# Gated linear attention spread over its projection's stream, and the first projection units moved into the residuals

## The edit

- `GLA_IN_ORDER` sorts the units of `gla_in` by heads: for head h first q, then k, then the two units of v; the eight gate units stay last.
- The steps of stage (7) and of stage (8) become steps with slot numbers in stage (6), as the attention has them in `attn_in`: head h starts at slot 48 + 28 h. The log gates' steps move to slots 24 to 94, in one piece for two key tiles and both directions (1088 columns in place of 544).
- The sums of squares are added up on POOL, so that one product per head takes the place of four. The root and its reciprocal are made per head in place of once for all four.
- `pe_low_rank` is gone. Its first part is done in `pe_first_unit` with split operands (six products of 48 rows per slot, by `wlr_high` and `wlr_low`, which ACT and DVE make at slots 100 and 102 of `attn_in`); its second part is `pe_up`, two products per slot at slots 11 to 18 of `gla_in`.
- `pe_first_unit` does unit 0 of `attn_in` and of `gla_in` inside the residual before it, slot by slot as `ah` and `al` come. The weight splits that these slots free (six on ACT, six on DVE) stand between the residual's own steps.
- The operands of `gla_out` are made slot by slot while the last unit of `gla_in` runs; its first two units wait for the last two evictions (`before`).
- Buffers move: `ex`, `F`, `kend3`, `sc3` to the place of `araw` (free by then), so that `ah` and `al` stay intact under the attention.

The core of the diff:

```diff
+GLA_IN_ORDER = [0, 4, 8, 9, 1, 5, 10, 11, 2, 6, 12, 13, 3, 7, 14, 15] + list(range(16, 24))
+A3, A3_GAP = 48, 28
...
+    yield from pe_up(k)
+    yield from pe_gla(k)
...
+def pe_first_unit(k, name, stage, i0, low_rank=False):
+    pe, s0 = k.pe, 8 * k.unit[name]
...
+    for q in range(8):
+        for kt in (2 * q, 2 * q + 1):
+            pe_sum(k, i0 + kt, T2, kt == 0, kt == KT - 1)
+        pe.wait_ge(k["operand_made"], 8 * stage + q + 1)
+        if low_rank:
+            for kt in (2 * q, 2 * q + 1):
+                for i, (w, a) in enumerate(((k.wlr_high, k.ah), (k.wlr_high, k.al), (k.wlr_low, k.ah))):
+                    m = pe.e.matmul(k.b(5, p=48), w[:, kt, :], a[:, kt, :], start=kt == 0 and i == 0,
...
+        pe_products(k, s0 + q, lambda j: k.b(j), lambda kt: k.ah[:, kt, 0:T2], lambda kt: k.al[:, kt, 0:T2],
+                    (2 * q, 2 * q + 1), lambda j, i: q == 0 and i == 0, lambda j, i: q == 7 and i == 1)
...
+    for h in range(4):
+        a = A3 + A3_GAP * h
+        steps += [(a + 7 + j, tokens, (h, j)) for j in range(3)] + [(a + 19 + c, scores, (h, c)) for c in range(5)]
+        steps += [(a + 29 + i, outs, (h, i)) for i in range(4)] + [(a + 37, summed, (h,))]
...
-    pe_residual(k, 48, T2)
+    pe_first_unit(k, "attn_in", 3, 48)
...
-    pe_residual(k, 64, T2)
-    pe_low_rank(k)
+    pe_first_unit(k, "gla_in", 5, 64, True)
     pe_project(k, "gla_in", 5)
-    run(pe_gla(k))
-    pe_to_y(k, k.unit["gla_out"], T2, 6, 2)
+    pe_to_y(k, k.unit["gla_out"], T2, 6, 2, "gla_in_evicted")
...
+        if u is not None and kt % 2 and kt >= 5:
+            act_split(k, 8 * u + (kt - 5) // 2 + RING)
...
+        a, x = A3 + A3_GAP * h, 24 + 16 * h
+        steps += [(x + 1, exponents, (h,)), (x + 3, logs, (h,))]
+        steps += [(a, front, (h, 0)), (a + 2, front, (h, 1))] + [(a + 8 + j, tokens, (h, j)) for j in range(3)]
+        steps += [(a + 25, placed, (h,))] + [(a + 30 + i, squares, (h, i)) for i in range(4)] + [(a + 38, root, (h,))]
+    steps += [(8 * (17 + p) + 1, lambda p: act_gate3(k, p), (p,)) for p in range(7)]
+    steps += [(185 + q, lambda q: act_high3(k, q), (q,)) for q in range(7)]
...
+            if u is not None and kt >= 5:
+                dve_split(k, 8 * u + (kt - 5) // 2 + RING)
...
+        steps += [(a + 3, keys, (h,)), (a + 4, ended, (h, 0)), (a + 7, ended, (h, 1))]
+        steps += [(a + 8 + c, queries, (h, c)) for c in range(5)] + [(a + 27, masked, (h,))]
+        steps += [(a + 31 + i, taken, (h, i)) for i in range(4)] + [(a + 40, recip, (h,))]
+        steps += [(a + 42 + i // 2, normed, (h, i)) for i in range(4)]
...
+        done = pool.step(pool.e.tensor_tensor(sq[:, 2 * j, :], sq[:, 2 * j, :], sq[:, 2 * j + 1, :], ALU.add))
```

More of the change, by code:

```diff
@@ L715, in pe_merge, with pe_to_y @@
                         lambda j, i: q == 3 and i == 1)
-def pe_to_y(k, u0, n, stage, turn):
+def pe_to_y(k, u0, n, stage, turn, before=None):
     pe = k.pe
@@ new lines, in act_gla, with act_gate3, act_high3 @@
+    for at, do, args in sorted(steps, key=lambda x: x[0]):
+        yield s0 + at
+        do(*args)
+def act_gate3(k, p):
+    pair = flat(k.proj2[:, 32 + 2 * p:34 + 2 * p, :])
+    k.act.wait_ge(k["gla_in_evicted"], 17 + p)
+    k.act.e.activation(pair, pair, ACT.Silu).then_inc(k["gates_made"], 1)
+def act_high3(k, q):
+    act = k.act
+    act.wait_ge(k["outs_gated"], 8 + q + 1)
+    act.wait_ge(k["eighth_multiplied"], 8 * k.unit["gla_out"] - 7 + q)
+    for kt in (2 * q, 2 * q + 1):
+        act.e.activation(k.ah[:, kt, :], k.proj2[:, 16 + kt, :], ACT.Copy).then_inc(k["operand_high"], 1)
@@ L1524, in dve_slot, with dve_unit @@
     k.dve_beside.upto(s)
-def dve_unit(k, u, beside=None):
-    for q in range(8):
+def dve_unit(k, u, beside=None, first=0):
+    for q in range(first, 8):
         dve_slot(k, 8 * u + q)
@@ L2097, in dve_gla_in @@
-    for c in range(24):
-        beside = (lambda q: exponents(c, q)) if c < 8 else (lambda q: sums(c - 8, q)) if c < 16 else None
-        dve_unit(k, u0 + c, beside)
-        dve_scaled(k, "gla_in", c, u0 + c, c)
+    dve, u0 = k.dve, k.unit["gla_in"]
+    for c, u in enumerate(GLA_IN_ORDER):
+        dve_unit(k, u0 + c, first=0 if c else 6)
+        dve_scaled(k, "gla_in", c, u0 + c, u)
 def dve_gla(k):
-    dve, proj, r = k.dve, k.proj2, 1.0 / 16
+    dve, proj, r, s0 = k.dve, k.proj2, 1.0 / 16, 8 * k.unit["gla_in"]
@@ L2348, in pool_gla, with added @@
                 pool.after(pool.step(m))
-            yield
+    def added(h, j):
+        sq = k.sq
+        pool.wait_ge(k["heads_squared"], 24 + 4 * h + 2 * j + 2)
+        done = pool.step(pool.e.tensor_tensor(sq[:, 2 * j, :], sq[:, 2 * j, :], sq[:, 2 * j + 1, :], ALU.add))
+        if j:
+            pool.after(done)
+            pool.e.tensor_tensor(sq[:, 0, :], sq[:, 0, :], sq[:, 2, :], ALU.add).then_inc(k["heads3_added"], 1)
+    steps = []
+    for h in range(4):
+        a, x = A3 + A3_GAP * h, 24 + 16 * h
+        steps += [(x + 12, subbed, (2 * h,)), (x + 20, subbed, (2 * h + 1,)), (a + 4, keys, (h,)), (a + 13, queries, (h,))]
+        steps += [(a + 32, added, (h, 0)), (a + 34, added, (h, 1))]
+    for at, do, args in sorted(steps, key=lambda x: x[0]):
+        do(*args)
 def pool_program(k):
```

468 lines of the change are left out of this document (237 added, 231 removed).

## The program it belongs to

```python
proj = hp @ w_in                       # q 1024, k 1024, v 2048, gate 2048, two low-rank inputs of 16
q, k, v, g_out, lr_f, lr_b = split(proj)
log_gate = log_sigmoid(lr @ up + bias) / 16          # forward and backward
# per head (4 heads: 256 key columns, 512 value columns), in chunks of 64 tokens:
b = cumsum(log_gate)                                  # within a chunk
q_dec, k_inv, k_end = q * exp(b), k * exp(-b), k * exp(b_last - b)
scores = q_dec @ k_inv.T                              # masked by time order
o = masked(scores) @ v + q_dec @ state                # forward; and again backward, strictly
o = rmsnorm(o_f + o_b) * o_norm                       # over the 512 columns of a head
return (o * silu(g_out)) @ w_out
h = h + rmsnorm(y, post_norm)                         # the residual after each layer
```

## Baseline

| | us |
|---|---|
| median of three runs (2750.29 to 2758.98) | 2753.66 |
| the profiled execution, its own time | 2754.33 |
| its span, first to last instruction | 2753.0 |
| PE busy in the span (share) | 2558.8 (93%) |
| DVE, ACT, POOL busy | 1747.6, 1350.4, 201.0 |
| mean granted TensorE clock (1 is full) | 0.949 |

### Profiler output for the unedited kernel

How to read it: one execution, slowest core, us unless ns; L and a number is a source line. 1 busy time by engine, 2 the same in 40 slices (tenths; PEclk the granted TensorE clock), 3 DMA queues, 4 the chain that set the end, 5 groups by cost and what they waited for, 6 DMA issues and landing times.

```text
span 2753.0 us, 42916 instructions
## 1 busy us (share of the span) xinstructions
PE 2558.8 (93%) x17831; PEld 2333.1 (85%) x17831; DVE 1747.6 (63%) x2820; ACT 1350.4 (49%) x2389; POOL 201.0 (7%) x231
## 2 busy tenths in 40 slices
PE   3789999999997999999999989999999899997897
PEld 2689898999996888888888869888889599995587
DVE  6867667777867775677666666565554556654255
ACT  2346556554445555555445555555654375442243
POOL 0011121200001000000000021111000200001101
PEclk7789999999998999999999989999999899997698
DMA  9966665679984886786667524333345155551032
GB/s 318 382 206 206 192 195 188 200 245 302 292 259 120 242 226 192 213 241 193 187 188 195 181 97 154 114 117 123 123 138 164 35 170 179 172 173 42 1 123 77
DMA packets 506592, 493.16 MB, mean 179 GB/s; under 512 B 15063, under 2 KB 480366, under 8 KB 506126
## 3 DMA queue, kind: packets, MB, share of 16 engines
q1 hardware_dynamic: 506398, 490.42, 57.3%
HBM read 488.28 MB, written 2.10 MB: 178 GB/s over the span
## 4 chain that ended last, share of the span: by engine, by line
PE 80%; DVE 10%; ACT 4%; DMA 3%; issue 2%; POOL 1%; SPq 0%; DVEq 0%; ACTq 0%
PE bank L463 18%; PE bank L446 14%; PE bank L448 14%; PE bank L447 14%; PE bank L465 9%; DVE acc L1546 2%; DMA araw<-in_w_ada_dram 2%; PE bank L953 2%; DVE wl L1516 2%; ACT wh L1002 1%; POOL X L2215 1%; PE bank L866 1%; DVE t L1884 1%; PE bank L840 1%; PE bank L639 1%
## 5 line engine op out<-in xcount | busy, mean ns | idle before, releaser
L1516 DVE TENSOR_TENSOR wl<-wraw,wh 128x512 fp32r<-128x512 f32 x1464 | 1020.2, 702 | 836.6 <-ACT wh L1002 834.3
L1002 ACT ACTIVATE wh<-wraw 128x512 fp32r<-128x512 f32 x1464 | 920.6, 632 | 1166.7 <-PE bank L448 768.5
L446 PE MATMUL bank<-ah,wh 128*128 128x272 f32 (+1 forms) x3488 | 1033.7, 296 | 40.5 <-issue 16.9
L448 PE MATMUL bank<-ah,wl 128*128 128x272 f32 (+1 forms) x3488 | 1005.9, 288 | 0.0
L447 PE MATMUL bank<-al,wh 128*128 128x272 f32 (+1 forms) x3488 | 1002.2, 287 | 0.0
L446 PEld LDWEIGHTS bank<-ah,wh 128*128 128x128 f32 x3488 | 667.7, 191 | 62.7 <-issue 29.3
L447 PEld LDWEIGHTS bank<-al,wh 128*128 128x128 f32 x3488 | 666.9, 191 | 4.0 <-issue 1.2
L448 PEld LDWEIGHTS bank<-ah,wl 128*128 128x128 f32 x3488 | 666.9, 191 | 0.0
L463 PE MATMUL bank<-pair,wh 128*128 128x512 f32 x1408 | 495.6, 396 | 8.1 <-DVE pair L1621 4.8
L465 PE MATMUL bank<-pair,wl 128*128 128x256 f32 x1408 | 396.0, 281 | 0.0
L463 PEld LDWEIGHTS bank<-pair,wh 128*128 128x128 f32 x1408 | 265.8, 189 | 70.0 <-DVE pair L1621 8.8
(11 more groups left out here) (336 smaller groups left out, 2207.2 us busy)
## 6 DMA issues: line engine op xcount, KB each, us to landing
araw<-in_w_ada_dram SPq DMA_DIRECT2D x192, 512.0 KB, 5.2
wraw<-in_w_ffn_in_dram SPq DMA_DIRECT2D x176, 512.0 KB, 5.3
wraw<-in_w_in_dram SPq DMA_DIRECT2D x74, 1024.0 KB, 6.1
wraw<-in_attn_w_in_dram SPq DMA_DIRECT2D x48, 1024.0 KB, 5.1
wraw<-in_gla_w_in_dram SPq DMA_DIRECT2D x48, 1024.0 KB, 5.3
wraw<-in_w_ffn_out_dram SPq DMA_DIRECT2D x40, 1024.0 KB, 5.3
wraw<-in_w_out_dram SPq DMA_DIRECT2D x16, 1024.0 KB, 7.0
wraw<-in_attn_w_out_dram SPq DMA_DIRECT2D x16, 1024.0 KB, 5.4
```

The source lines that it names most:

```text
L446: pe.e.matmul(out(j), wh, ah(kt), start=first(j, i), stop=False, skip_group_check=True)
L448: m = pe.e.matmul(out(j), wl, ah(kt), start=False, stop=last(j, i), skip_group_check=True)
L1002: act.e.activation(k.wh[:, s % RING, :], src, ACT.Copy).then_inc(k["high_made"], 1)
L1516: dve.e.tensor_tensor(k.wl[:, r, :], src, k.wh[:, r, :].bitcast(F32), ALU.subtract).then_inc(k["low_made"], 1)
```

## Timing with the edit

Change in run time: -3.3%.

The changed kernel took 2661.5 us (median of 4 runs, 2658.89 to 2666.95) against 2754.0 us for the kernel before (4 runs): a ratio of 0.9665, with a 95% interval of 0.9654 to 0.9677. A second set of runs gave 2662.2 us and the same ratio, 0.9665 (0.9644 to 0.9687). The forecast was 2656 with a range of 2635 to 2692. The profiled execution took 2666.95 us, so it is one of the longer ones; its span is 2665.6 us, 87.4 us shorter than that of before.

A forecast was written before the change was run, and what follows sets the result against it. `gla_in` is bound by PE; the stretches after it by no engine, PE, ACT, DVE and POOL waiting in turn; residuals by DVE. 139.3 - 77.4 + 30.3 + 6.0 = 98.2 us off 2754.33 gives 2656 us, range 2635 to 2692.

The forecast's parts named there:

- M3 to M4: End of `gla_in` to end of unit 1 of `gla_out`: of 163.5 us only two units, 24.2 us, remain.
- M2: End of unit 0 of `gla_in`, at 2209.3 before: comes 30.3 us earlier, at 2179, with ends 2174 and 2202.
- Rival 2: Both residuals stay at half clock, so PE is late in both: 38 us more, 2694 us; chance 10%.
- M1: End of unit 0 of `attn_in`, at 1651.7 before: comes 6 us earlier, at 1645.7, with ends 1643 and 1661.
- M2 to M3: End of unit 0 to end of `gla_in`, 277.8 us before: head work, changes of product and waits add 77.4 us.
- theory B: Experiments' account of the 12.2 us surplus in `gla_in`: every step interrupting the stream of products costs more than assumed.
- changes of product: PE in `gla_in` changes kind of product some 60 times at 0.1 us: 6 us, with ends 0 and 12.
- waits: PE in `gla_in` waits behind long steps on ACT and DVE: 8 us, with ends 0 and 25.
- The burst at slots 73 to 76: Head 3's log-gate burst meets head 1's start in `gla_in`: ACT has 11.7 us of work, PE may wait 2.5 us.
- rival 1: Each of 18 table loads on ACT becomes a PE wait of 1.28 us: 23 us more, 2679 us; chance 15%.
- POOL, costed at nothing: POOL's head steps, some 10 us a head of 43 us, cost nothing; lateness would show as PE's wait for scores.
- Rival 3: Clock falls to half in `gla_in` from each head's scores to its sum: four heads cost 166 us, 2822; chance 3%.

The follow-up runs named there:

- the spread gates: Log gates' steps of the heads begin at slots 24, 36, 61, 91 in place of 24, 40, 56, 72 of the changed kernel: 2653.8 us, ratio 0.9635.
- the joined outputs: On top of the spread gates and joined scores, all four output steps of a head behind one slot: 2652.1 us, ratio 0.9627.
- joined scores: All five score steps of a head behind one slot: 2654.1 us against the changed kernel alone, 2652.5 us together with the spread gates.

## Looking back

### Why the prediction was right, and where not

The time, 2661.5, lies 5.5 us above the forecast. The profiled execution, which the marks come from, lies some 11 above it, so the steps below account for a longer run; they went as follows.

- **M3 to M4**, 139.3 us to go: 140.7 went. PE was busy 22.61 of 23 us there, so the operands of `gla_out` do cost nothing.
- **M2**, 30.3 us: 29.6. The pace was as described: the last `al` ended 19.6 us behind the residual's first sums before and 23.0 after, 3.4 more, where six splits had been costed at 4.1: five of them stand ahead of it, the sixth behind. The prediction read the end of the last `al` before, 2167.9, from the earlier trace rows; in the trace one more follows, which ends at 2168.65. The clock rose inside the residual, and earlier than the 2156 expected; 0.79 and 1.00 in the two rows here stand against the 0.52 of the earlier trace rows. Rival 2 did not come.

```profile
2148.00:2152.00 4.00, 4.00 (x24) 3.60 (x24) 4.00 (x8) 2.21 (x5) 2.27 (x3) 0.79 0.00 0
2152.00:2156.00 4.00, 4.00 (x29) 3.72 (x28) 4.00 (x6) 2.31 (x6) 2.52 (x3) 1.00 0.00 0
```

  Undoing the overlap showed that 10.8 us of the 29.6 are the overlap itself (8 to 9 by the medians); the rest is log gates moved and low-rank work made cheaper.
- **M1**, 6.0 us: 6.8, of which 0.7 lies in block 1, ahead of the residual. Undoing it cost 7.1 us.
- **M2 to M3**, 77.4 us: 89.6. The mechanism was right (PE's own work, at full clock but for the stretch behind a wait), the sizes of some terms were off. The work can be read off the spread gates, where PE never waits: there a term is the time between the stream's products that its steps take up. The *scores*, 24 us, took 30.4: the earlier trace rows has the five chunks side by side, where they partly overlap, and the change pulls them apart. The *log gates*, 7.4 us, took 9.6 (1.20 us for four passes, where a pass was priced at 0.23 from a run of 65), and the *outputs*, 24.9 us, 26.9. *Transposes and sums*, 7.1 us together, took 5.9. The *changes of product*, 6 us, took 5.5: the 0.1 us, chosen between 0 and 0.2, is what the rows show. These are 78.3 of the 79.4 us; 1.1 us has no place. So an interruption as such cost what was assumed, against theory B, and what cost more were the steps themselves, the scores above all. The *waits*, 8 us, were 10.2: 3.0 for POOL (360.2 - 357.2), 2.7 for the burst on ACT (359.9 - 357.2), and 4.5 for the half clock behind it (367.4 less the rest, and again 364.4 - 359.9). That the 8 us came so near is in part luck, since nearly half of the 10.2 is the clock, which the prediction had at 1.00.
- **Signs.** Units with a head beside them took up to 20 us, also with full clock and no wait (19.9 with the gates spread), where the prediction gave 13 to 16. And one of its signs of being wrong came, a clock below 1.00 in `gla_in`; the other two (waits on `wl` above 15 us, residuals above 45 us) did not.
- **The burst at slots 73 to 76** came at the place and nearly at the size given, 1.8 us for 2.5. The fifteen table loads elsewhere cost PE no more than the 0.5 us that it waits for weight splits, and with the gates spread all eighteen cost it nothing, so rival 1 did not come.
- **POOL, costed at nothing**, is the step that failed in kind. POOL's work was near the ten us a head (43.4 us for four with the gates spread), but head 0's queries stand beside DVE's scans and splits, and there POOL is held up: they took 9.2 us, and cost 3.0. The prediction's own sign for it, PE's wait for the scores, is what the trace shows.
- **Rival 3** (half clock in `gla_in`) has a grain of truth: the clock does fall there, but only behind a wait, for 3 to 10 us, and then rises while head 0's outputs are still being made.
- **The table loads** are followed by the next step after 0.01 us, as before (1.28 us at 2296.77, next step at 2298.06), so the sum without a drain was the right one.

The spread of the changed kernel's runs, 11 us, can't be put down to these waits. With the gates spread runs lie within 2 us (2652.88 to 2654.76), but the joined outputs, with no such wait either, spread over 6.6 us (2648.14 to 2654.69) and the kernel before over 13 (2748.90 to 2762.11), and block 1 alone differs by up to 10 us between profiles. The profile shows one run of each kernel, so whether the long runs are those with the half clock was not seen.

The better versions are those with the gates spread, with or without joined scores: 2652 to 2654 us, 8 to 10 us below the changed kernel and 0.963 of the kernel before.

### What to carry to other kernels

Work that fills the gaps of a stream of products costs its passes at the clock of the stream, and this can be priced well from the rows of the kernel before; but take the price of a step from a place where it stands as alone as it will stand, since small products that overlap when they are neighbours lose that when they are spread, and add a price for each return to the stream (0.10 us here). Look for the slot where two in-order queues meet a burst, and for POOL's steps beside dense steps of DVE: here one wait of 1.8 us was, in some runs, followed by a stretch at half clock that cost 4.5 us. Such a table of slots is worth a second pass after the first profile, as moving three numbers gave 8 us here.

### What the hardware showed that was not expected

- After a wait of PE of 1.8 us the granted clock fell to 0.50 in three of seven profiles, for some 10 us in two and some 3 us in one, with PE busy all the time; in the other four it stayed at 1.00. After a wait of 2.8 us it fell to 0.50 in one profile of three, for some 6 us. So the longer wait was not the surer one, and what decides stays open.
- Behind the steps that interrupt the stream of products with 272 columns, the second product began 0.22 us after the first (mean of 57), where products in the stream follow each other after 0.13 us.
- Three POOL steps of 128 x 128 took 6.75 us or 2.78 us beside the same steps of DVE, and in the second case DVE's were stretched instead, one from 0.17 us to 0.80.
- Chunks of 64-row scores cost 7.6 us a head when apart and 6.0 when neighbours, while the 128-row outputs take longer in a row (6.96 us against 6.64).
